# Low parts of the own tokens' feed-forward weights: which engine makes them

**Trace summary.** How to read it: one execution, slowest core, us unless ns; L and a number is a source line. 1 busy time by engine, 2 the same in 40 slices (tenths; PEclk the granted TensorE clock), 3 DMA queues, 4 the chain that set the end, 5 groups by cost and what they waited for, 6 DMA issues and landing times.

```text
span 1755.8 us, 24745 instructions; the slowest of 8 cores (1738.3 to 1755.8 us)
## 1 busy us (share of the span) xinstructions
PE 1696.6 (97%) x10684; PEld 1314.5 (75%) x10684; DVE 1033.3 (59%) x1114; ACT 557.2 (32%) x727; POOL 405.4 (23%) x162
## 2 busy tenths in 40 slices
PE   7999999988998999999999999999999999999997
PEld 5777788867776668888888888888886678465775
DVE  5566789633355587557557557557555733222776
ACT  5444311233354451111111111111114530143676
POOL 2444332222323412222222222222221163000000
PEclk9999999999999899999999999999999999899898
DMA  5122253535435401111111111111111021863992
GB/s 185 48 91 90 91 162 108 133 123 152 120 87 167 145 15 59 49 48 48 49 49 48 49 48 49 48 49 48 49 48 36 13 72 49 274 205 130 334 327 87
DMA packets 77085, 174.59 MB, mean 99 GB/s; under 512 B 26408, under 2 KB 32936, under 8 KB 76976
## 3 DMA queue, kind: packets, MB, share of 16 engines
q1 hardware_dynamic: 48496, 149.50, 26.6%
q10 hardware_dynamic: 28480, 23.50, 4.3%
HBM read 153.55 MB, written 19.40 MB: 98 GB/s over the span
## 4 chain that ended last, share of the span: by engine, by line
PE 88%; DVE 5%; ACT 2%; issue 2%; POOL 1%; DMA 1%; SPq 0%; DVEq 0%; ACTq 0%; POOLq 0%
PE ps L741 41%; PE ps L1128 13%; PE ps L1413 5%; PE ps L1201 4%; PE ps L953 3%; PE ps L1275 3%; PE ps L856 2%; PE ps L1085 2%; PE ps L763 1%; PE ps L1289 1%; PE ps L798 1%; PE ps L1098 1%; PE ps L889 1%; PE ps L1223 1%; PE ps L1328 1%
## 5 line engine op out<-in xcount | busy, mean ns | idle before, releaser
L714 POOL TENSOR_TENSOR w_lo<-w_raw,w_hi 128x1024 fp32r<-128x1024 f32 x117 | 295.9, 2530 | 704.5 <-ACT w_hi L2350 701.5
L741 PE MATMUL ps<-u_hi,w_hi 128*128 128x512 f32 x1072 | 337.2, 396 | 12.8 <-DVE w_lo L1516 10.5
L741 PE MATMUL ps<-u_lo,w_hi 128*128 128x512 f32 x1072 | 331.3, 390 | 0.0
L741 PE MATMUL ps<-u_hi,w_lo 128*128 128x512 f32 x1072 | 331.0, 390 | 0.0
L741 PEld LDWEIGHTS ps<-u_hi,w_hi 128*128 128x128 f32 x1072 | 201.2, 189 | 61.0 <-DVE w_lo L1516 10.7
L741 PEld LDWEIGHTS ps<-u_lo,w_hi 128*128 128x128 f32 x1072 | 201.8, 188 | 42.4
L741 PEld LDWEIGHTS ps<-u_hi,w_lo 128*128 128x128 f32 x1072 | 201.8, 188 | 42.3
L2350 ACT ACTIVATE w_hi<-w_raw 128x1024 fp32r<-128x1024 f32 x79 | 83.5, 1058 | 339.3 <-PE ps L741 221.9
L700 POOL TENSOR_TENSOR w_hi<-w_raw,cst 128x1024 fp32r<-128x1024 f32 x38 | 97.9, 2578 | 340.1 <-PE ps L741 147.8
L1885 DVE TENSOR_TENSOR o<-o,ps 128x1024 f32<-128x1024 f32 x72 | 87.5, 1215 | 44.4 <-PE ps L1128 43.8
L1128 PE MATMUL ps<-f_hi,w_hi 128*128 128x512 f32 x320 | 99.8, 393 | 0.1
(11 more groups left out here) (385 smaller groups left out, 2914.9 us busy)
## 6 DMA issues: line engine op xcount, KB each, us to landing
w_raw<-weights SPq DMA_DIRECT2D x120, 512.0 KB, 3.5
ring<-own_weights SPq DMA_DIRECT2D x114, 512.0 KB, 8.4
x<-xT SPq DMA_DIRECT2D x8, 512.0 KB, 12.6
o_scr<-o_st ACTq DMA_DIRECT2D x16, 256.0 KB, 5.0
o<-o_scr SPq DMA_DIRECT2D x4, 1024.0 KB, 9.8
h<-xT SPq DMA_DIRECT2D x8, 512.0 KB, 10.1
bon_scr<-q ACTq DMA_DIRECT2D x4, 512.0 KB, 2.6
kap_scr<-k_st ACTq DMA_DIRECT2D x4, 512.0 KB, 3.4
```

Source lines behind the costliest of these rows:

```text
L714: nc.gpsimd.tensor_tensor(lo[:], w_raw[s][:], hi[:].bitcast(F32), ALU.subtract).then_inc(w_ready, 1)
L741: ins = mm(acc[:, c], w[s][:, k, :], x[:, c], start=start and j == 0, stop=stop and j == 2)
```

**Old kernel.**

| | before |
|---|---|
| time, median of 3 (us) | 1746.66 (1745.0 to 1747.91) |
| the profiled execution: time, span of the slowest core (us) | 1757.6, 1755.8 |
| spans of the 8 cores (us) | 1738.3 to 1755.8 |
| PE busy, share of span | 1696.6 us, 97% |
| DVE busy | 1033.3 us, 59% |
| ACT busy | 557.2 us, 32% |
| POOL busy | 405.4 us, 23%; 0 after 1500 us |
| the changed stage, 1620 to 1740 us of the span: granted clock of PE by 10 us | 0.81 to 0.93 up to 1700 us, then 1.00 (0.98 in the last) |
| PE (matmul and weight load) waiting for a weight's low part, 1612 to 1732 us | 3.1 us and 4.9 us |

**Computes.**

```python
D_FF_2 = 4 * D_MODEL            # 4096, D_MODEL = 1024
u = rms_norm(h, g_mlp[i])
h = h + jnp.square(jax.nn.relu(u @ w_ff1[i])) @ w_ff2[i]
ple_gate = jax.nn.sigmoid(rms_norm(h, g_ple[i]) @ w_ple_gate[i])
h = h + ple_gate * (p[i] @ w_ple_proj[i])
```

**Change tried.** Units at places 3 and 6 of each group of 8, from the second group on (14 of the 64), get their low part from GpSimd instead of VectorE. GpSimd's instructions for them stand behind all its others, and count on the semaphore that its earlier weight parts use. TensorE waits for whichever engine makes the part.

```diff
+POOL_LOWS = [p for p in range(KT, OW_PP - OW_FF) if p % KT in (3, 6)]
+DVE_LOWS = [p for p in range(len(SPLIT_UNITS)) if p not in POOL_LOWS]
...
+        def low_made(place):
+
+            if place in POOL_LOWS:
+                return w_ready, UNITS + POOL_LOWS.index(place) + 1
+            return d_wl.at(DVE_LOWS.index(place), "lo")
...
+            for place in POOL_LOWS:
+                n = SPLIT_UNITS[place]
+                pool.wait_ge(*a_wh.at(place, "hi"))
+                nc.gpsimd.tensor_tensor(own_lo[n % RING][:], ring[n % RING][:], own_hi[place % HB][:].bitcast(F32), ALU.subtract).then_inc(w_ready, 1)
...
             def product_split(n0, acc, hi, lo, first=True, last=True):
                 for k in range(KT):
-                    pe.wait_ge(*d_wl.at(n0 + k - OW_FF, "lo"))
+                    pe.wait_ge(*low_made(n0 + k - OW_FF))
                     split_steps(n0 + k, acc, hi, lo, k, HALVES, first, last).then_inc(own_used, 1)
                     yield k
...
             def weight_lows():
                 for n in SPLIT_UNITS:
-                    dve.wait_ge(*a_wh.at(split_place(n), "hi"))
-                    lo_of(own_lo[n % RING][:], ring[n % RING][:], own_hi[split_place(n) % HB][:]).then_inc(*d_wl.inc("lo"))
+                    if split_place(n) in DVE_LOWS:
+                        dve.wait_ge(*a_wh.at(split_place(n), "hi"))
+                        lo_of(own_lo[n % RING][:], ring[n % RING][:], own_hi[split_place(n) % HB][:]).then_inc(*d_wl.inc("lo"))
                     yield
```

More of the change, by code:

```diff
@@ L1476, in gate_unit @@
                 if k < PG_SPLIT:
-                    pe.wait_ge(*d_wl.at(split_place(n), "lo"))
+                    pe.wait_ge(*low_made(split_place(n)))
                     return split_steps(n, ps[3], u5_hi, u5_lo, k, cols, True, False)
```

**After the run.** The edit cost 1.0% of the run time.

| | before | after |
|---|---|---|
| time, median of 5 runs each (us) | 1747.91 | 1767.85 |
| ratio of after to before (95% interval) | | 1.0105 (1.0091 to 1.0119) |
| the profiled execution: time, span of the slowest core (us) | 1757.6, 1755.8 | 1763.33, 1761.2 |
| first to last product of a low part with u_hi, on that core (us) | 119.0 (1626.3 to 1745.3) | 135.1 (1615.4 to 1750.5) |
| matmuls waiting for a low part, on the 8 cores (us) | 2.2 to 3.5 | 17.3 to 19.4 |

The kernel became slower by 1.05%, about 18.4 us (0.0105 of 1747.91). The ratio leaves disturbed runs out; the plain medians don't, so it is the number to go by. The loss lies in the changed stage: on the profiled cores it is 16.1 us longer (135.1 less 119.0), and TensorE's waits for low parts grew by 14.2 to 16.5 us, core by core.

A forecast was written before the change was run, and what follows sets the result against it. TensorE was taken to bound the stage, at 1.36 us a unit. Late GpSimd parts, 0.7 + 0.8 + 1.0 + 0.6 + 0.6 = 3.7 us, added to 1746.66 gave about 1750.4 us, range 1746.5 to 1754.5.

The forecast's parts named there:

- GpSimd's part comes too late at place 3 of the groups with a turn, and at unit 62: Net loss 0.7 us in down1, 0.8 in up2, 1.0 in down0, 0.6 in down2; 0.6 at unit 62.
- TensorE's wait of 0.38 us at place 5 vanishes: In down1, TensorE's later arrival at place 5 removes its 0.38 us wait, cutting the 1.2 us stop to net 0.7.
- Place 6 elsewhere has room: Outside the last group, GpSimd's low part at place 6 comes in time; no loss was counted there.
- GpSimd slowed by a busy VectorE would add: GpSimd's low parts, put at about 2.53 us, could take longer beside a busy VectorE; no size given.
- VectorE gets freed: VectorE loses 14 low parts of about 1.22 us; this removes no further waits, as it wasn't waited for there.
- Pauses may raise TensorE's clock and give part of it back: TensorE's clock, 0.81 to 0.93 up to 1700 us, may rise through pauses and offset part of the loss; unsized.

**Why the prediction was wrong.**

The main cause of the slow-down is a collision between GpSimd and VectorE over the reading of SBUF. GpSimd's low part reads two tiles of SBUF, and so do VectorE's low parts and its low part of the hidden block (e_lo). In these traces the one that begins second stands nearly still until the other ends: with the change VectorE's low parts of 1.22 us took up to 2.56 us and e_lo 3.42 us, each ending 1.08 us behind GpSimd's part, and TensorE waited 2.35 to 2.54 us for such a late low part in each of the four groups with a turn. The direct proof: with the old kernel's work unchanged and 14 subtractions of GpSimd added that nobody waits for, the kernel took 1.37% (23.8 us) more; with 14 fills in their place, which only write, it took 1.0002 of the time before (0.9987 to 1.0017).

The forecast was 1750.4 us (1746.5 to 1754.5), 3.7 us slower; measured was 1.05%, 18.4 us. Point by point:

- **GpSimd's part comes too late at place 3 of the groups with a turn, and at unit 62: right.** 1.2 us was said for place 3 of down1, and 0.9 to 1.5 us was measured in the four groups. At unit 62 TensorE waited 1.25 us, 0.85 us more than before, where 0.6 us more was said. With the late arrival alone (GpSimd filling unused tiles for 2.4 us instead of subtracting, and TensorE multiplying the high part once more in place of the low part that isn't made) the kernel was 2.8 us slower (0.04% to 0.28%), where 3.7 us was forecast.
- **TensorE's wait of 0.38 us at place 5 vanishes, "since it now arrives later than VectorE": this step failed.** It took VectorE's length as fixed at 1.22 us while a second engine was put beside it. The wait rose to 2.35 to 2.54 us in each of the four groups, because e_lo and the low part behind it stood still during GpSimd's part for place 6. With fills in place of GpSimd's subtractions the wait did vanish, so it is the collision that broke this step.
- **"Place 6 elsewhere has room": true of the part itself, wrong for the kernel.** Its own part came in time everywhere but in the last group. But place 6 given to GpSimd alone cost 15.3 us (0.70% to 1.07%), and place 3 alone 5.4 us (0.20% to 0.42%): the harmless looking place was the dear one, as GpSimd takes its turn there just ahead of the low part that TensorE needs next.
- **"GpSimd slowed by a busy VectorE would add": the contention was named, but in the direction that costs little, and it got no term in the sum.** GpSimd's parts took 2.8 to 2.9 us instead of 2.4 where they met VectorE; the dear direction was VectorE slowed by GpSimd.
- **VectorE gets freed: hardly.** Its 71 parts had cost 83.7 us busy, the 57 left cost 78.9 us.
- **"Pauses may raise TensorE's clock and give part of it back": they took some as well, and this cost wasn't in the sum.** Behind three of the four waits of 2.35 to 2.54 us TensorE's granted clock was 0.5 for some 3.4 us, that is the lower level, 1.2 GHz, at which one unit took 2.7 us instead of 1.36. By this estimate each stretch cost half its length, 1.7 us, some 5 us in all. Something was given back too: between 1600 and 1740 us the time at a granted clock of 0.81 was 70 to 76 us on the 8 cores before and 20 to 36 us after. That the pauses did this fits, but isn't shown: it is one profiled execution of each kernel.

The account, from the profiled executions. After the change TensorE waited 10 us at place 5 in four waits, 6.1 us for GpSimd's parts in five, and 2.1 us at the stage's start; the old kernel's waits for low parts were 3.1 us in all. That is 15.1 us more, and the three stretches at the lower clock add some 5 us: 20 us by estimate. The stage was only 16.1 us longer, because the profiled core of the old kernel ran some 66 us of it at a granted clock of 0.81 and that of the new one some 30 us. With the same matmuls at clock 1.00 throughout (the run with 14 fills) TensorE's busy time in the stage was 107.9 us, against 115.9 in the old kernel's profile and 116.8 in the new one's. The 18.4 us of the ratio (15.9 to 20.8) is the number for the kernel as a whole.

Nothing of this needed a run to be suspected. The trace before had it, in an earlier stage where both engines work, in the timeline:

```profile
682.58 2.77 POOL L714 TENSOR_TENSOR w_lo<-w_raw,w_hi 128x1024 fp32r<-128x1024 f32 x1 [8.77 <-ACT w_hi L2350]
683.12 4.62 DVE L1871 SCALAR_TENSOR_TENSOR sums<-fpg,par,sums 128x1024 f32<-128x1024 f32 x2
...
770.84 2.48 POOL L714 TENSOR_TENSOR w_lo<-w_raw,w_hi 128x1024 fp32r<-128x1024 f32 x1 [9.68 <-ACT w_hi L2350]
771.43 1.22 DVE L1885 TENSOR_TENSOR o<-o,ps 128x1024 f32<-128x1024 f32 x1 [0.36 <-PE ps L1128]
...
802.61 2.97 DVE L1865 TENSOR_SCALAR sq<-fpu,par 128x1024 f32<-128x1024 f32 x1
802.64 2.39 POOL L714 TENSOR_TENSOR w_lo<-w_raw,w_hi 128x1024 fp32r<-128x1024 f32 x1 [8.49 <-ACT w_hi L2350]
```

VectorE's multiply and add, which reads two tiles of SBUF, took 1285 ns in the median and 3302 ns at most; the first of the two at 683.12 is that one. Its addition with one of its inputs in PSUM (`o<-o,ps`) kept its 1.22 us inside GpSimd's subtraction, here and in eight more places. So it isn't GpSimd's arithmetic that slows VectorE, but both engines' reading of SBUF. The groups with one input in PSUM have means of 1215 to 1225 ns on the page; only the multiply and add, with a mean of 1422 ns against its median of 1285, gave a hint there. The last pair is another form: VectorE's instruction there reads only one tile of SBUF besides small parameters, took 0.81 us at the shortest, and 2.97 us here, ending 0.55 us behind GpSimd's although it began 0.03 us ahead. So two inputs in SBUF are not a condition of every collision.

The Trainium skill states a rule for the pairing of this case, in "SBUF — State Buffer", section "Who interferes with whom": "A DVE instruction with two SBUF inputs contends with a GpSimd instruction that reads SBUF", and not with one that only writes. The runs here agree on both halves: 1.37% slower with reads, no difference with fills. Of this pairing the Trainium skill says in "SBUF — State Buffer", section "Summary: rules for kernel authors", that the second to issue blocks fully until the first is done; VectorE's ends, 1.08 us behind GpSimd's, agree.

**What to carry to other kernels.**

Before work is moved to GpSimd, look at what VectorE runs at the same moment. Where both read their inputs from SBUF, as here, the move didn't add an engine, it added a queue, and a job of 2.4 us was put in front of one of 1.2 us. Look for the shortest and the longest of a group and for the ends in the timeline, not for means, and ask which VectorE instruction stands just behind the slot that GpSimd takes, not only when the moved part itself is needed. A long pause of TensorE can cost more than its length, since the clock may fall behind it (some 1.7 us more each time here).

**What the runs showed of the hardware that was not expected.**

- The exclusion of VectorE and GpSimd depends on GpSimd's reading: its subtraction of two SBUF tiles stretched VectorE's low parts to 2.56 us, its fill of 128x2048 (1.81 us) left them at 1.22 us.
- It goes both ways. GpSimd's subtraction of a low part took 2.36 to 2.43 us with the way free and, but for one of 2.60, 2.8 to 2.9 us when VectorE was in the middle of a part.
- Waits of TensorE for a part of up to 1.5 us (place 3 alone, and the late arrival alone) were followed by no fall of the clock. In the profiles of the changed kernel and of the runs here with edits, waits of 1.86 to 2.07 us were followed by one in three of seven cases, and waits of 2.31 to 2.57 us in nine of twelve. The fall lasted some 3.0 to 3.5 us. What decides whether it comes was not tested.
